# Convolutions read from PSUM with one tap on ScalarE, and reordered head steps, in a hybrid state-space trunk

## What was changed

The padded buffers go. ScalarE makes the last tap and the bias of a convolution straight from the PSUM bank (`conv_begin`), and VectorE adds the other three taps, each reading the bank at a shift and writing a shorter stretch. A bank is free for TensorE when its convolution is done. One product of the RG-LRU moves ahead of a wait, because ScalarE now writes over `xr` and `ab`. In the heads, ScalarE's exponentials stand ahead of the copies and the rounding, the squares for the norm move from VectorE to ScalarE, TensorE takes the KV chunks in halves, one KV chunk earlier, and the norm's power sums stand inside the first chunk of the output projection.

```diff
 (ScalarE)
-            def pad_copy(c, n):
+            def conv_begin(c, dst, j, taps, tap_step, bias):
                 make_hi(2 * c + 5)
-                if n >= 2:
-                    act.wait_ge(convolved, n - 1)
-                leave(c, xpad[:, n % 2, :, 3:3 + S], ACT.Copy, pad_filled)
+                act.wait_ge(chunk_used, c + 1)
+                for b in range(2):
+                    col = taps + 3 * tap_step + j + b
+                    last = act.activation(dst[:, j + b, :], bank_of(c)[:, b, :], ACT.Identity,
+                                          bias=par[:, bias + j + b:bias + j + b + 1], scale=par[:, col:col + 1])
+                last.then_inc(conv_begun, 1)
+                if c != 19:
+                    make_hi(2 * c + 6)
...
             for c in range(12, 20):
-                pad_copy(c, c - 8)
+                if c == 12:
+                    act.wait_ge(xr_used, 1)
+                if c == 16:
+                    act.wait_ge(scanned, 1)
+                conv_begin(c, xbc, 2 * (c - 12), SCW, 16, SCB)
                 if c > 12:
                     silu(c - 13)
             silu(7)
...
+            def ssd_square(q):
+                act.wait_ge(ssd_gated, q + 1)
+                act.activation(xsT[:, q, :], zs[:, q, :], ACT.Square).then_inc(ssd_squares, 1)
...
+            decay_exp(0)
+            act.wait_ge(lru_out, 1)
+            kv_copy(0)
+            kv_copy(1)
+            act.activation(aT_hi[:, :, :], gg, ACT.Copy).then_inc(lru_hi, 1)
+            for q in range(1, 8):
+                decay_exp(q)
+                ssd_square(q - 1)
+                if q > 1:
+                    kv_copy(q)
+            ssd_square(7)
 (TensorE)
             for s in range(WIDE):
-                pe.wait_ge(pad_filled, 4 + s + 1)
+                pe.wait_ge(convolved, 4 + s + 1)
                 in_chunk(4, s)
...
+            kv_half(1, 0)
+            kv_half(1, 1)
+            for q in range(8):
+                if q > 1:
+                    kv_half(q, 1)
+                if 0 < q < 7:
+                    kv_half(q + 1, 0)
                 if q < 7:
                     decay_rows(q + 1)
                 ssd_heads(q)
...
+            project_rows(OUT0, lru_T, 0, (0, 2), True, False, halves=(0,))
+            power()
+            project_rows(OUT0, lru_T, 0, (0, 2), True, False, halves=(1,))
 (VectorE)
-            def convolve(n, buf, dst, j, taps, tap_step, bias):
-                dve.wait_ge(pad_filled, n + 1)
-                for tap in range(4):
+            def convolve(n, dst, j, taps, tap_step):
+                src = wide[:, n % WIDE, :].rearrange("p (j s) -> p j s", j=2)
+                dve.wait_ge(conv_begun, n + 1)
+                for tap in range(3):
                     if tap:
-                        dve.wait_ge(tap_done, n * 3 + tap)
+                        dve.wait_ge(tap_done, n * 2 + tap)
+                    late = 3 - tap
                     for b in range(2):
-                        o = dst[:, j + b, :]
-                        src = xpad[:, buf, b, tap:tap + S]
+                        o = dst[:, j + b, late:S]
                         col = taps + tap * tap_step + j + b
-                        if tap == 0:
-                            last = dve.tensor_scalar(o, src, par[:, col:col + 1], par[:, bias + j + b:bias + j + b + 1],
-                                                     ALU.mult, ALU.add)
-                        else:
-                            last = dve.scalar_tensor_tensor(out=o, in0=src, scalar=par[:, col:col + 1], in1=o,
-                                                            op0=ALU.mult, op1=ALU.add)
-                    last.then_inc(convolved if tap == 3 else tap_done, 1)
+                        last = dve.scalar_tensor_tensor(out=o, in0=src[:, b, 0:S - late], scalar=par[:, col:col + 1],
+                                                        in1=o, op0=ALU.mult, op1=ALU.add)
+                    last.then_inc(convolved if tap == 2 else tap_done, 1)
...
+            dve.tensor_tensor(ib, ib, xr, ALU.mult).then_inc(xr_used, 1)
+            dve.wait_ge(xr_used, 1)
             dve.wait_ge(decay_made, 1)
...
-            step(dve.tensor_tensor(ib, ib, xr, ALU.mult))
             dve.wait_ge(lru_root, 1)
...
-                step(dve.tensor_tensor(zs[:, q, :], zs[:, q, :], xs, ALU.mult))
-                dve.tensor_tensor(xs, zs[:, q, :], zs[:, q, :], ALU.mult).then_inc(ssd_squares, 1)
+                dve.tensor_tensor(zs[:, q, :], zs[:, q, :], xs, ALU.mult).then_inc(ssd_gated, 1)
```

More of the change, by code:

```diff
@@ L175, in hybrid_trunk_kernel @@
         bd = scratch[:, 0:2048].rearrange("p (w j c) -> p w j c", w=2, j=KT)
-        xpad = scratch[:, 2048:2048 + 4 * (S + 3)].rearrange("p (b j s) -> p b j s", b=2, j=2)
         cbm = scratch[:, 3088:3088 + 1536].rearrange("p (g l) -> p g l", g=GROUPS)
@@ L228, in hybrid_trunk_kernel @@
         dtA_made, seg_made, rate_made = sem("dtA_made"), sem("seg_made"), sem("rate_made")
-        padded, pad_filled, tap_done, convolved = sem("padded"), sem("pad_filled"), sem("tap_done"), sem("convolved")
+        conv_begun, tap_done, convolved = sem("conv_begun"), sem("tap_done"), sem("convolved")
+        xr_used, scanned, ssd_gated = sem("xr_used"), sem("scanned"), sem("ssd_gated")
         wide_freed = sem("wide_freed")
@@ L452, in _ @@
                       allow_small_or_imprecise_dtypes=True).then_inc(consts_made, 1)
-            pool.memset(xpad[:, :, :, 0:3], 0.0).then_inc(padded, 1)
             pool.wait_ge(ring_landed[0], 16)
@@ L602, in _ @@
             make_hi(UNITS + 1)
-            def pad_copy(c, n):
+            def conv_begin(c, dst, j, taps, tap_step, bias):
                 make_hi(2 * c + 5)
-                if n >= 2:
-                    act.wait_ge(convolved, n - 1)
-                leave(c, xpad[:, n % 2, :, 3:3 + S], ACT.Copy, pad_filled)
-            act.wait_ge(padded, 1)
+                act.wait_ge(chunk_used, c + 1)
[6 more added lines that the diff above has]
+                    make_hi(2 * c + 6)
             for c in range(4):
-                pad_copy(c, c)
+                conv_begin(c, xr, 2 * c, LCW, 8, LCB)
                 if c == 0:
@@ L660, in _, with decay_exp, kv_copy @@
             silu(7)
[L661 to L674, removed]
-                else:
-                    n = (q - 4) // 2
-                    make_hi(2 * (KV0 + q) + 5)
-                    act.wait_ge(chunk_used, KV0 + q + 1)
+            make_hi(2 * KV0 + 4)
+            def decay_exp(q):
+                act.wait_ge(seg_made, q + 2)
+                act.activation(mt[:, q % 2, :, :], mt[:, q % 2, :, :], ACT.Exp).then_inc(seg_exp, 1)
+            def ssd_square(q):
+                act.wait_ge(ssd_gated, q + 1)
+                act.activation(xsT[:, q, :], zs[:, q, :], ACT.Square).then_inc(ssd_squares, 1)
+            def kv_copy(m):
+                c = KV0 + m
+                make_hi(2 * c + 4)
+                if m < 4:
+                    act.wait_ge(chunk_used, c + 1)
+                    act.activation(kT[:, 2 * m:2 * m + 2, :], bank_of(c), ACT.Copy).then_inc(wide_freed, 1)
+                elif m % 2:
+                    n = (m - 4) // 2
+                    act.wait_ge(chunk_used, c + 1)
                     for t in range(T):
@@ L681, in _ @@
                             .then_inc(wide_freed, 1)
[L682 to L685, removed]
+                make_hi(2 * c + 5)
+            decay_exp(0)
[9 more added lines that the diff above has]
+            ssd_square(7)
+            make_hi(2 * OUT0 + 4)
             preload(ACT.Sqrt)
@@ L836, in split_product, with project_T @@
                 last.then_inc(half_used if half == 0 else chunk_used, 1)
-            def project_T(c, src, needs=None):
+            def project_T(c, src, needs=None, halves=(0, 1)):
                 def product(k, w, acts, first, last_pass):
@@ L845, in product, with project_rows @@
                     return last
-                for half in range(2):
+                for half in halves:
                     split_product(c, half, src, product, needs)
-            def project_rows(c, src, n, banks, first_half, last_half, needs=None):
-                for half in range(2):
+            def project_rows(c, src, n, banks, first_half, last_half, needs=None, halves=(0, 1)):
+                for half in halves:
                     u = 2 * c + half
@@ L907, in _ @@
             for s in range(WIDE):
-                pe.wait_ge(pad_filled, s + 1)
+                pe.wait_ge(convolved, s + 1)
                 in_chunk(1, s)
@@ L933, in _, with kv_half @@
             for s in range(WIDE):
-                pe.wait_ge(pad_filled, 4 + s + 1)
+                pe.wait_ge(convolved, 4 + s + 1)
                 in_chunk(4, s)
-            pe.wait_ge(pad_filled, 8 + 1)
-            pe.wait_ge(misc_freed["dve"], frees("dve", "norm1_3"))
-            project_T(KV0, mem_T)
+            def kv_half(m, half):
+                c = KV0 + m
```

(59 more changed lines are left out.)

## The computation

```python
def causal_dwconv(x, w, bias):          # 4 taps, one weight per channel and tap
    k, c = w.shape
    y = lax.conv_general_dilated(x, w[:, None, :], window_strides=(1,), padding=[(k - 1, 0)], ...)
    return y + bias

def hybrid_mixer(hn, w_in, ...):
    proj = hn @ w_in
    z, xbc, dt_raw, xr, gr = ...                        # columns of proj
    xbc = silu(causal_dwconv(xbc, ssd_conv_w, ssd_conv_b))   # 2048 channels
    xs, bm, cm = ...                                    # columns of xbc
    y = ssd_chunked(xs, dt, a, bm, cm) + xs * ssd_d     # decay = exp(masked differences)
    y_ssd = gated_rmsnorm(y, z, ssd_norm)               # u = y * silu(z); u * rsqrt(mean(u * u))
    xr = causal_dwconv(xr, lru_conv_w, lru_conv_b)      # 1024 channels
    y_lru = rg_lru(xr, ...) * gelu(gr)                  # a scan along the tokens
    return concatenate([y_ssd, y_lru]) @ w_out

h = x
h = h + hybrid_mixer(rmsnorm(h), ...)
h = h + memory_cross_attention(rmsnorm(h), rmsnorm(mem), w_q, w_kv, w_o)
h = h + moe_ffn(rmsnorm(h), ...)                        # top 4 of 32 experts
return rmsnorm(h)
```

## Baseline

| what | value |
|---|---|
| time, median of 3 runs | 1343.31 us (1342.94 to 1343.60) |
| profiled execution: time, span | 1343.19 us, 1341.3 us |
| busy over the span: TensorE, VectorE, ScalarE, GpSimd | 1197.7, 396.8, 243.7, 237.3 us |
| chain that ended last: TensorE, DMA, "issue", GpSimd, VectorE | 51%, 21%, 13%, 10%, 3% |
| taps of the convolutions on VectorE, L1361 and L1358 | 72 of 944 ns mean, 24 of 404 ns mean |
| low part of a unit on GpSimd, L486 | 88 of 2560 ns mean |
| high part of a unit on ScalarE, L577 | 88 of 1055 ns mean |
| DMA busy share, 100 to 204 us and 402 to 1325 us | 0.41 and 0.99 |

### One profiled run, no edit

The page is one execution under the profiler, slowest core; times in us unless marked ns, Lnnn a source line. Parts: engine busy times, 40 slices in busy tenths (PEclk is TensorE's granted clock), DMA queues, the critical chain, the costliest instruction groups (busy, mean ns, idle before and its releaser), DMA issues.

```text
span 1341.3 us, 15598 instructions
## 1 busy us (share of the span) xinstructions
PE 1197.7 (89%) x6158; PEld 651.2 (49%) x6158; DVE 396.8 (30%) x728; ACT 243.7 (18%) x371; POOL 237.3 (18%) x127
## 2 busy tenths in 40 slices
PE   5978779898989999999999898888989888898987
PEld 5878768677864443434434242333424243242423
DVE  2847997642441221111211110121111012111102
ACT  3567344345430000000000000000000000000001
POOL 6648665677430000000000000000000000000000
PEclk8989899999989998999999999999999999999999
DMA  7434433334597999999999999999999999999995
GB/s 220 139 118 126 135 117 126 126 128 156 225 375 288 394 425 415 426 424 428 424 429 425 428 424 426 428 423 430 424 429 424 426 428 424 428 425 428 425 426 238
DMA packets 78035, 454.48 MB, mean 339 GB/s; under 512 B 6704, under 2 KB 35568, under 8 KB 45232
## 3 DMA queue, kind: packets, MB, share of 16 engines
q1 hardware_dynamic: 75568, 451.00, 82.5%
q0 software_dynamic: 688, 1.86, 0.6%
q10 hardware_dynamic: 1744, 1.14, 0.3%
HBM read 452.92 MB, written 1.05 MB: 338 GB/s over the span
## 4 chain that ended last, share of the span: by engine, by line
PE 51%; DMA 21%; issue 13%; POOL 10%; DVE 3%; ACT 1%; SPq 0%; POOLq 0%; DVEq 0%
DMA ring<-in_w_gate_up_dram 21%; PE misc L1141 19%; PE misc L1195 17%; POOL w_lo L486 9%; PE misc L1113 5%; PE wide L864 2%; PE wide L842 2%; PE wide L1120 1%; PE wide L871 1%; PE misc L1129 1%; DVE scratch L1614 1%; DVE scratch L1630 1%; ACT scratch L779 1%; PE misc L1158 1%; DMA ring<-in_w_in_dram 0%
## 5 line engine op out<-in xcount | busy, mean ns | idle before, releaser
L1141 PE MATMUL misc<-ring,scratch 128*64 128x512 f32 x1984 | 445.8, 598 | 36.7 <-DMA ring<-in_w_gate_up_dram 35.9
L1141 PEld LDWEIGHTS misc<-ring,scratch 128*64 128x64 f32 x1984 | 134.7, 137 | 330.6 <-issue 252.4
L486 POOL TENSOR_TENSOR w_lo<-ring,w_hi 128x1024 fp32r<-128x1024 f32 x88 | 223.6, 2560 | 135.7 <-ACT w_hi L577 135.4
L1195 PE MATMUL misc<-ring,scratch 128*64 128x512 f32 x1024 | 223.3, 593 | 13.6 <-ACT scratch L779 13.6
L1613 DVE TENSOR_SCALAR scratch<-misc 128x512 f32<-128x512 f32 x32 | 22.1, 692 | 519.6 <-PE misc L1141 519.6
L1195 PEld LDWEIGHTS misc<-ring,scratch 128*64 128x64 f32 x1024 | 84.6, 137 | 141.3 <-issue 139.5
L577 ACT ACTIVATE w_hi<-ring 128x1024 fp32r<-128x1024 f32 x88 | 92.2, 1055 | 107.4 <-PE wide L842 55.5
L842 PE MATMUL wide<-aT_hi,w_hi 128*128 128x256 f32 x384 | 82.4, 298 | 17.9 <-ACT w_hi L577 15.5
L842 PE MATMUL wide<-aT_lo,w_hi 128*128 128x256 f32 x384 | 81.2, 295 | 0.0
L1113 PE MATMUL misc<-scratch,xn 128*128 128x128 f32 x544 | 70.5, 290 | 11.3 <-DVE scratch L1614 9.0
L1113 PEld LDWEIGHTS misc<-scratch,xn 128*128 128x128 f32 x544 | 67.3, 201 | 15.1 <-issue 13.6
(11 more groups left out here) (278 smaller groups left out, 972.7 us busy)
## 6 DMA issues: line engine op xcount, KB each, us to landing
ring<-in_w_gate_up_dram SPq DMA_DIRECT2D x124, 2048.0 KB, 22.6
ring<-in_w_down_dram SPq DMA_DIRECT2D x128, 1024.0 KB, 24.8
ring<-in_w_in_dram SPq DMA_DIRECT2D x20, 1024.0 KB, 5.4
ring<-in_w_kv_dram SPq DMA_DIRECT2D x8, 1024.0 KB, 5.1
ring<-in_w_out_dram SPq DMA_DIRECT2D x8, 1024.0 KB, 5.0
ring<-in_w_q_dram SPq DMA_DIRECT2D x4, 1024.0 KB, 5.0
ring<-in_w_o_dram SPq DMA_DIRECT2D x4, 1024.0 KB, 5.0
xbc<-in_w_gate_up_dram SPq DMA_DIRECT2D x2, 2048.0 KB, 12.2
```

Source lines behind the costliest of these rows:

```text
L486: pool.tensor_tensor(w_lo[:, n % UNITS, :, :], slot_view(slot)[:, KH * half:KH * (half + 1), :], w_hi[:, n % UNITS, :, :], ALU.subtract).t ...
L1141: last = pe.matmul(ps[SLOTS * half:SLOTS * (half + 1), n * BANK:(n + 1) * BANK], xsel[:, k, SLOTS * b:SLOTS * (b + 1)], weights(p, chunk)[ ...
L1195: last = pe.matmul(pair_ps[0][SLOTS * b:SLOTS * (b + 1), n * BANK:(n + 1) * BANK], actT[:, b, f % 4, SLOTS * (f // 4):SLOTS * (f // 4 + 1) ...
```

## Forecast, written ahead of the run

VectorE was taken to bound the stretch of the SSD's convolutions, TensorE after the change. Gains of 7, 18 and 4 us in three stretches and 4 us of clock made 33 us: 1310 us, 1301 to 1324 in 8 of 10 cases.

## Timing with the edit

Faster: a run takes 2.4% less time than it did.

The kernel takes 1310.17 us after the change (median of 4 executions, 1308.72 to 1312.38) against 1343.14 us before it: a ratio of 0.9757, with a 95% interval of 0.9746 to 0.9768. That is 33.0 us less. The profiled execution of after is the longest of the four (1312.38 us, span 1310.5 us), so the two traces show 30.8 us of it.

The account below looks back on a forecast made before the run.

Parts of the forecast that it names:

- A convolution falls from about 7.5 to 2.8 us and TensorE becomes the bound: SSD's convolutions: each takes 2.8 us instead of about 7.5, under TensorE's 5.75 us a chunk, so TensorE bounds the stretch.
- the 4.7 us of the forecast: Second stretch: each of the SSD's eight convolutions was to take 4.7 us less, part of the 18 us there.
- A tap from SBUF is slowed by GpSimd: Convolutions: six SBUF taps take 6.89 us while GpSimd rounds, 2.71 us while it waits; with a PSUM operand 2.8 us.
- The recurrence's product, moved into a wait, takes 4.5 us off: Second stretch: moving the recurrence's product into a wait shortens VectorE's chain by 4.5 us, part of the 18 us.
- 7 us of TensorE's idle time back in the first stretch: 41 to 100 us: about 7 of 9.7 us idle return, from the first four convolutions and the memory's norm.
- the ways to end slower: PSUM taps still collide with GpSimd, hold banks and stop TensorE, plus table loads: about 1350 us; slower by over 0.2%, 0.03.
- 18 us back in the second stretch: 100 to 204 us: 18 of 20.1 us idle return, from the recurrence's moved product and eight faster convolutions.
- 4 us back in the third stretch: 204 to 292 us, the heads: 4 of 7.9 us idle return, about 0.5 us a pair of heads.
- 4 us of clock: First two stretches, granted clocks 0.91 and 0.93: work stretched after stalls was to give back 4 us.
- The experts keep their length and start earlier by the whole gain: Experts, DMA share 0.99: released by the dense part's end, their stream starts earlier by the whole gain, its length unchanged.
- ScalarE pays 0.25 us more a convolution: Convolutions: ScalarE pays 0.25 us more for each, and the squares, which it has room for.
- The feared reload of a table between Identity and SiLU: ScalarE: each change between Identity and Silu loads its table, 1.28 us; part of the slower case of about 1350 us.

## Looking back

### Why the prediction was right, and which of its terms were off

The prediction was 1310 us (1301 to 1324); measured were 1310.17 us. The total is right, but its terms are not: the two largest were too high, two were too low, and the errors cancelled. That the median came within 0.2 us of the forecast is luck.

The main cause of the measured gain is that VectorE's taps stopped waiting for GpSimd. Before, both operands of a tap lay in SBUF and 16 of 72 taps took 2475 to 2630 ns, where the median was 485 ns; with one operand in PSUM no tap took over 484 ns. With the taps alone put back on SBUF copies the kernel took 1326.3 us, 16.1 us of the 33.0 us lost again, and VectorE worked 44.5 us without a gap on the SSD's convolutions. With only the convolutions and the recurrence changed the kernel took 1319.5 us, 23.6 us less than before. The smaller parts are the heads' new order (6.2 us alone), the recurrence's moved product (4.1 us) and the tap on ScalarE (2 to 3 us); a few us of the 33.0 us were not assigned to a part.

Step by step:

- *A convolution falls from about 7.5 to 2.8 us and TensorE becomes the bound.* Right: the six taps took 2.7 us, VectorE then waited some 3 us at each of the last four convolutions, and these started 5.7 to 5.8 us apart. But the forecast took 7.5 us for all eight of the SSD's convolutions. Five had taken that long; the eight took 50.1 us together, so they gave VectorE back some 3.6 us each and not the 4.7 us of the forecast.
- *A tap from SBUF is slowed by GpSimd.* Right, but the mean of 944 ns hid how: a tap is not slowed, it waits for a rounding's end or is not touched.
- *The recurrence's product, moved into a wait, takes 4.5 us off.* Right: with the product put back alone the kernel took 1315.4 us against 1311.3 us, 4.1 us more.
- *7 us of TensorE's idle time back in the first stretch (41 to 100 us before: the RG-LRU's four convolutions and the memory's norm).* Too high: idle time there fell from 9.7 to 5.6 us, by 4.1 us. The 6.05 us in front of 77.43 us, behind the memory's norm, went as forecast. But the first convolution started at 51.44 us in place of 48.99 us: four tiny steps of the time-step chain on VectorE each took about 2.4 us under GpSimd's rounding (41.88 to 51.4 us), where before three did, as the rounding now ran further ahead (five in a row from 41.87 us, before three from 41.48 us). And the change keeps a bank until its convolution is done, so TensorE, which before could go on as soon as the bank was copied, idled 4.56 us for that bank at 54.18 us, where it had idled 2.00 us. The sum of the prediction put this new wait at nothing; it named held banks only among the ways to end slower.
- *18 us back in the second stretch (100 to 204 us before: the recurrence and the SSD's eight convolutions).* Too high, the largest miss: idle time fell from 20.1 to 7.1 us, by 13.0 us. The stall in front of the heads went (from 6.85 us at 197.89 us to 0.76 us). But ScalarE still stood 10.0 us in front of the first SiLU until the scan and the first convolution were through, and TensorE idled 4.19 us at 143.41 us for the weights that ScalarE rounds behind it, where it had idled 5.84 us before.
- *4 us back in the third stretch (204 to 292 us before: the heads and their norm), 0.5 us a pair of heads.* Too low: idle time from the heads to the norm's end fell from 7.9 to 1.1 us. The eight pairs alone went from 61.2 to 54.0 us, 0.9 us a pair, and with the heads' order changed alone the kernel took 6.2 us less. Which of its parts (exponentials first, KV halves, squares on ScalarE) does it was not tested.
- *4 us of clock.* Somewhat low: with about the same instructions TensorE's busy time in the first two stretches fell by 5.6 us (133.2 to 127.6 us), and their granted clock rose from 0.91 and 0.93 to 0.94 and 0.96. In the third stretch busy time fell by 1.0 us too, but at a granted clock of 1.00 before and after, so this is not clock; what it is stays open.
- *The experts keep their length and start earlier by the whole gain.* Right: their first bias product starts 30.6 us earlier and the trace ends 30.8 us earlier.
- *ScalarE pays 0.25 us more a convolution.* It paid 0.4 us (1.00 us for the two halves of a bank against 0.58 us for the copy), and no cost shows: with the tap taken off ScalarE the kernel was not faster (1313.4 us). The feared reload of a table between Identity and SiLU did not come: no table load stands between 123.0 and 173.5 us, where ScalarE alternates between them.

In the two traces the terms add up to 30.5 us (4.1, 13.0 and 6.8 us of idle time, 5.6 us of clock, and the 1.0 us that is neither), where the prediction had 33. The median's further 2 us belong to executions other than the traced one.

Moving a tap to ScalarE is a small part of the gain: with all four taps on VectorE, from PSUM, a convolution took 3.7 us and the kernel 1313.4 us, and TensorE's stalls of 4.56 and 4.19 us grew to 5.62 and 5.22 us.

### What to carry to other kernels

Where a tile comes out of TensorE anyway, let VectorE read it from PSUM while GpSimd works in SBUF, rather than from a copy; the copy itself took ScalarE 0.58 us, but each tap on it may wait for the end of a GpSimd instruction. Look at the min, median and max of such a group, not at its mean: a median at full speed beside a maximum of one GpSimd instruction is the sign of waiting, and the cure is to move an operand or the place in the order, not to make the operation shorter. And when a copy goes away, ask what now holds the buffer: here TensorE got a new wait for the bank, which ate part of the gain.

### What the runs showed of the hardware that was not expected

Tiny instructions of VectorE can wait for GpSimd as long as large ones. The start of the first rounding's run and VectorE's steps beside it in the trace of after:

```profile
41.87 11.81 POOL L485 TENSOR_TENSOR w_lo<-ring,w_hi 128x1024 fp32r<-128x1024 f32 x5 [3.51 <-ACT w_hi L576]
...
41.88 2.43 DVE L1365 TENSOR_SCALAR lru_rate<-sp 128x8 f32<-128x8 f32 x1
...
44.30 2.38 DVE L1369 SCALAR_TENSOR_TENSOR dtA<-sp,expA 128x16 f32<-128x16 f32 x1
...
48.99 2.41 DVE L1375 COPY d_col<-heads_bc 64x8 f32<-64x8 f32 x2
51.44 10.46 DVE L1390 SCALAR_TENSOR_TENSOR xbc<-wide,par,xbc 128x253 f32<-128x253 f32 x24
```

A product over 8 columns with a constant, which has one SBUF input, takes 2.43 us, the length of a rounding, as does a pair of copies of 8 columns (the second alone 2.23 us), which took 0.36 us before the change, outside a rounding. The Trainium skill, "SBUF — State Buffer", section "Who interferes with whom", says that copies and `tensor_scalar` can enter modes that use the ports shared with GpSimd; the trace agrees for these two forms. Not every small copy waits: one of a single column (`sp<-seg_bias`, 128x1) took 0.15 us at 223.57 us of before, within a rounding that ran from 221.66 to 224.23 us.

GpSimd waits for VectorE in the same way. All roundings of before as one line:

```profile
L486 POOL TENSOR_TENSOR w_lo<-ring,w_hi x88: 2339/2408/4425, 20.0 to 376.6; 128x1024 fp32r<-128x1024 f32 x88
```

The longest, 4425 ns, began at 116.30 us, inside the recurrence's product of 114.01 to 118.49 us, which has two SBUF inputs.

The last point is what a stall costs beyond itself. Two stretches of after, behind TensorE's stall of 4.56 us that ended at 54.18 us:

```profile
54.20:59.30 5.10, 5.10 (x24) 5.10 (x25) 4.96 (x13) 0.00 (x0) 0.00 (x0) 0.50 0.37 130
59.40:65.00 5.60, 5.60 (x49) 5.60 (x48) 5.53 (x9) 4.80 (x8) 3.82 (x2) 1.00 0.10 14
```

TensorE is busy throughout both, but in the first its granted clock is 0.50 (1.2 GHz) and it gets through 24 matmuls, in the second, 0.5 us longer, it is 1.00 (2.4 GHz) and it gets through 49. So filling stalls gave back more than their length: in the two stretches whose clock rose, up to the heads, 17.1 us of idle time and 5.6 us of busy time went.
